# Delta rule: norms three blocks behind the projection in place of four, and two gate products moved ahead of the last two heads' turns

### What is the reference?

```python
qkv = modulate(x, norm1_g, sh1, sc1) @ w_in          # columns of q, k, v; the gate's columns as well
q, k, v = split(silu(conv3(qkv)))                    # 4 heads of 128 each
q = q * rsqrt(sum(q * q) + EPS) * 128 ** -0.5        # l2_normalize, by head
k = k * rsqrt(sum(k * k) + EPS)
...
a_mat = eye + beta * (k @ k.T) * decay_strict        # chunks of 64 tokens
w, u = triangular_solve(a_mat, [beta * exp(G) * k, beta * v])
# scan over the chunks, in two directions: u -= w @ S; o = q' @ S + aqk @ u; S = g * S + k'.T @ u
y = rms_norm(o, gdn_norm_g) * silu(gate)
```

### What was edited?

The squares, sums and roots of the norms run three products earlier (6, 7 and 8 behind), the normalisation three blocks behind. The first three sums use bank 6 alone, the attention's last tile is moved out of bank 7 after the first normalisation. The gate products of the first head are formed at the end of the projection stage, each in front of the turns of one of the last two v heads, into banks 2 and 3; the delta rule's stage keeps the other six, and ScalarE takes four gate copies in between its units in place of two.

```diff
+    sum_bank = lambda i: 6 if i < 2 else 6 + i % 2
+    e.gate_mm = e.keep_sem("gd_gatemm")
...
             def squares_sum(i):
                 s, n = ranges[norms[i][1]]
-                if i == 0:
+                if i == 3:
                     pe.wait_ge(s_cat, TL)
                 pe.wait_ge(s_sq, i + 1)
-                if i >= 2:
-                    pe.wait_ge(s_ln, i - 1)
-                nc.tensor.matmul(e.ps[:, 6 + i % 2, 0:n], e.const("ones"), sq[:, i % 2, 0:n], start=True, stop=True).then_inc(s_ss, 1)
+                if i >= 1:
+                    pe.wait_ge(s_ln, i if i < 3 else i - 1)
+                nc.tensor.matmul(e.ps[:, sum_bank(i), 0:n], e.const("ones"), sq[:, i % 2, 0:n], start=True, stop=True).then_inc(s_ss, 1)
...
-                if 0 <= i - 10 < len(norms):
-                    squares_sum(i - 10)
+                if 0 <= i - 7 < len(norms):
+                    squares_sum(i - 7)
...
-            v_tokens(NB - 2, 0, 3)
-            v_tokens(NB - 1, 0, 3)
+            loaded(6)
+            for g, turned in ((0, NB - 2), (1, NB - 1)):
+                pe.wait_ge(s_raw, NQ - 1 + g)
+                for k in range(KD):
+                    ins = nc.tensor.matmul(e.ps[:, 2 + g, :], w[:, 0, k, 0:P], e.hT[:, k, LC + 512 * g:LC + 512 * g + 512], start=(k == 0), stop=(k == KD - 1))
+                ins.then_inc(e.gate_mm, 1)
+                v_tokens(turned, 0, 3)
...
-                if 0 <= i - 9 < len(norms):
-                    square(i - 9)
-                if 0 <= i - 11 < len(norms):
-                    root(i - 11)
+                if 0 <= i - 6 < len(norms):
+                    square(i - 6)
+                if 0 <= i - 8 < len(norms):
+                    root(i - 8)
...
-                for t in range(max(2 * m - 1, 0), min(2 * m + 1, TL)):
+                for t in range(max(2 * m - 1, 0), min(2 * m + 1, TL - 1)):
                     attention_out(t)
...
-                if m >= 4:
-                    for i in range(raw_of(m - 5) if m > 4 else 0, raw_of(m - 4)):
+                if 3 <= m < 2 * GH + 3:
+                    for i in range(raw_of(m - 4) if m > 3 else 0, raw_of(m - 3)):
                         normalise(i)
+                        if i == 0:
+                            attention_out(TL - 1)
...
+    GATES_AT = (2, 5, 10, 15)
...
+    gate_bank = lambda g: 2 + g if g < 2 else 6 + g % 2
...
-            for h in range(GH):
+            for h in range(1, GH):
...
-                    if g >= 2:
+                    if g >= 4:
                         pe.wait_ge(gate_ev, g - 1)
                     for k in range(KD):
-                        i = KD * g + k
+                        i = KD * (g - 2) + k
...
-                if n == 4 or n == 13:
-                    gate_out(n // 13)
-            for g in range(2, 2 * GH):
+                if n in GATES_AT:
+                    gate_out(GATES_AT.index(n))
+            for g in range(len(GATES_AT), 2 * GH):
                 gate_out(g)
```

More of the change, by code:

```diff
@@ L812, in root @@
                     act.wait_ge(s_nrm, i - NI + 1)
-                nc.scalar.activation(inv[:, i % NI, 0:n], e.ps[:, 6 + i % 2, 0:n], ACT.Sqrt, bias=e.eps[:, 0:1]).then_inc(s_ln, 1)
+                nc.scalar.activation(inv[:, i % NI, 0:n], e.ps[:, sum_bank(i), 0:n], ACT.Sqrt, bias=e.eps[:, 0:1]).then_inc(s_ln, 1)
             act.wait_ge(s_var, 1)
@@ L994, in stage_gdn @@
     both = lambda name: [e.sem(f"gd_{name}{d}") for d in range(2)]
-    gate_mm, gate_ev, gate_st = e.sem("gd_gatemm"), e.sem("gd_gateev"), [e.keep_sem(f"gd_gatest{i}") for i in range(2)]
+    gate_bank = lambda g: 2 + g if g < 2 else 6 + g % 2
+    gate_mm, gate_ev, gate_st = e.gate_mm, e.sem("gd_gateev"), [e.keep_sem(f"gd_gatest{i}") for i in range(2)]
     turned, kt_tr = e.sem("gd_turned"), both("kttr")
@@ L1232, in _ @@
             n = 0
-            for h in range(GH):
-                if h % 2 == 0:
-                    pe.wait_ge(s_w[h // 2], 16 * 4)
+            for h in range(1, GH):
+                if h == 2:
+                    pe.wait_ge(s_w[1], 16 * 4)
                 for r in range(2):
                     g = 2 * h + r
-                    if g >= 2:
+                    if g >= 4:
                         pe.wait_ge(gate_ev, g - 1)
                     for k in range(KD):
-                        i = KD * g + k
-                        ins = nc.tensor.matmul(ps[:, 6 + g % 2, :], w[:, h // 2, k, (h % 2) * P:(h % 2 + 1) * P],
+                        i = KD * (g - 2) + k
+                        ins = nc.tensor.matmul(ps[:, gate_bank(g), :], w[:, h // 2, k, (h % 2) * P:(h % 2 + 1) * P],
                                                hT[:, k, LC + 512 * r:LC + 512 * r + 512], start=(k == 0), stop=(k == KD - 1))
@@ L1339, in gate_out @@
                     act.wait_ge(gate_st[g % 2], 16 * (g // 2))
-                nc.scalar.activation(go[:, g % 2], ps[:, 6 + g % 2, :], ACT.Copy).then_inc(gate_ev, 1)
+                nc.scalar.activation(go[:, g % 2], ps[:, gate_bank(g), :], ACT.Copy).then_inc(gate_ev, 1)
                 act.wait_ge(gate_ev, g + 1)
```

### What did one profiled run look like?

The page is one execution under the profiler, slowest core; times in us unless marked ns, Lnnn a source line. Parts: engine busy times, 40 slices in busy tenths (PEclk is TensorE's granted clock), DMA queues, the critical chain, the costliest instruction groups (busy, mean ns, idle before and its releaser), DMA issues. The chain is left out here.

```text
span 3519.0 us, 38439 instructions
## 1 busy us (share of the span) xinstructions
PE 3257.9 (93%) x14240; PEld 1864.4 (53%) x14240; DVE 2241.1 (64%) x3666; ACT 905.9 (26%) x1793; POOL 842.3 (24%) x700
## 2 busy tenths in 40 slices
PE   7998999977996599999988999999899799999999
PEld 2446765546853233333334564355444688887443
DVE  4727844766465666666648778899476877776510
ACT  3006733433521111111113233233411222221000
POOL 0003410035700011010001100143330566664000
PEclk9999999988997799999999999999999899999999
DMA  7400000034343588888854032212312112221600
GB/s 265 172 0 25 1 14 24 25 110 113 97 156 158 186 337 347 338 348 338 322 194 149 30 71 93 66 63 73 134 41 103 60 67 72 72 72 69 254 24 36
DMA packets 204827, 450.59 MB, mean 128 GB/s; under 512 B 73449, under 2 KB 111497, under 8 KB 191953
## 3 DMA queue, kind: packets, MB, share of 16 engines
q1 hardware_dynamic: 195218, 416.67, 33.0%
q0 software_dynamic: 8272, 29.38, 2.8%
q10 hardware_dynamic: 1152, 2.10, 0.2%
HBM read 392.03 MB, written 54.89 MB: 127 GB/s over the span
## 5 line engine op out<-in xcount | busy, mean ns | idle before, releaser
L3976 PE MATMUL psum<-arena 128*128 128x256 f32 x2156 | 479.7, 384 | 20.4 <-ACT arena L4063 15.3
L3976 PEld LDWEIGHTS psum<-arena 128*128 128x128 f32 x2156 | 412.7, 192 | 87.4 <-ACT arena L4063 22.5
L2045 PE MATMUL psum<-arena 128*64 128x512 f32 x896 | 395.6, 599 | 1.1 <-ACT arena L2126 1.1
L2046 PE MATMUL psum<-arena 128*64 128x512 f32 x896 | 395.6, 599 | 0.0
L2045 PEld LDWEIGHTS psum<-arena 128*64 128x64 f32 x896 | 120.7, 138 | 247.1 <-issue 242.1
L4301 PE MATMUL psum<-arena 128*128 128x512 f32 x512 | 221.8, 595 | 7.8 <-DMA arena<-hid_scratch 7.8
L2075 PE MATMUL psum<-arena 128*128 128x512 f32 x512 | 227.5, 601 | 1.1 <-ACT arena L2163 1.1
L771 PE MATMUL psum<-arena 128*128 128x512 f32 (+1 forms) x512 | 198.3, 540 | 1.1 <-PEq L486 1.1
L3327 POOL TENSOR_SCALAR arena<-arena 128x128 f32<-128x128 f32 (+7 forms) x64 | 112.9, 1776 | 339.6 <-DVE arena L3363 339.6
L3237 PE MATMUL psum<-arena 128*128 128x512 f32 x400 | 183.8, 602 | 3.5 <-ACT arena L3299 3.2
L500 POOL TENSOR_TENSOR arena<-arena 128x1280 f32<-128x1280 f32 x32 | 93.0, 2906 | 369.5 <-DVE arena L618 369.5
(11 more groups left out here) (620 smaller groups left out, 5933.6 us busy)
## 6 DMA issues: line engine op xcount, KB each, us to landing
arena<-in_w_gate_dram SPq DMA_DIRECT2D x32, 2048.0 KB, 9.5
arena<-in_w_up_dram SPq DMA_DIRECT2D x32, 2048.0 KB, 15.0
arena<-in_w_down_dram SPq DMA_DIRECT2D x32, 2048.0 KB, 13.2
arena<-in_w_mod_dram SPq DMA_DIRECT2D x11, 2048.0 KB, 8.1
arena<-gd_rows SPq DMA_DIRECT2D x56, 256.0 KB, 4.1
hid_scratch<-arena SPq DMA_DIRECT2D x21, 512.0 KB, 2.8
arena<-in_w_in_dram SPq DMA_DIRECT2D x5, 2048.0 KB, 18.5
arena<-in_w_ffn_gate_dram SPq DMA_DIRECT2D x5, 2048.0 KB, 8.6
```

What stands on the lines that cost most here:

```text
L2045: nc.tensor.matmul(ps[lo, bank, :], left[:, k], right["gate"][:, k], start=first and k == 0, stop=last and k == 3, skip_group_check=not first)
L2046: ins = nc.tensor.matmul(ps[hi, bank, :], left[:, k], right["up"][:, k], start=first and k == 0, stop=last and k == 3, skip_group_check=no ...
L3976: ins = nc.tensor.matmul(out, l[:, k], r[:, k], start=first and k == 0, stop=k == 1, skip_group_check=not first)
```

### How fast was the old version?

| what | value |
|---|---|
| time, median of 3 runs | 3520.12 us (3517.25 to 3521.46) |
| profiled execution, span from first to last instruction | 3519.0 us |
| mean granted TensorE clock (share of full speed) | 0.966 |
| TensorE matmul, busy | 3257.9 us (93%) |
| VectorE, busy | 2241.1 us (64%) |
| ScalarE, busy | 905.9 us (26%) |
| GpSimd, busy | 842.3 us (24%) |

### What happened to the run time?

The kernel needs nearly the same time, 0.16% more.

| what | before | after |
|---|---|---|
| time, median of 20 runs each | 3519.57 us | 3524.65 us |
| range of the runs | 3515.85 to 3524.47 us | 3518.72 to 3534.93 us |
| ratio after / before, 95% interval | | 1.0016 (1.0010 to 1.0023) |
| profiled execution, span | 3519.0 us | 3521.0 us |
| projection stage, first matmul to the delta rule's first matmul | 254.3 us | 256.8 us |

The changed kernel is slower, by 0.16%, some 5 us. The last two rows are differences of start times in the timelines. The two touched stages together lost 3.5 us in the profiled execution; the stage ahead of them, which the change does not touch, was 2.4 us longer there, and later stages were shorter, so the spans alone say less than the stages.

A forecast was written before the change was run, and what follows sets the result against it. TensorE's order bounds the projection, VectorE's late normalisations its tail, VectorE's inverses the delta rule's loop start; +2.5 us in the projection and -4.7 us in the delta rule give about 2 us faster, 3518 us, 8 in 10 between 3512 and 3523.5.

The forecast's parts named there:

- The front loses 3.5 us net, the stage ends 2.5 us later: Projection: one bank for three sums brings waits of about 3 and 2 us; the old 1.48 us wait goes.
- The table load is part of the first wait: Projection's front: the first wait, about 3 us, is a copy, a square, a table load (1.28 us) and a root.
- The late normalisations leave the tail and the gate products take their room: Projection's tail: two gate products, about 14 us, replace the last normalisations; the last copy ends about 1 us earlier.
- In the delta rule 4.7 us are won: 3.7 us of VectorE's wait for the eighth gate product, 1 us by a warm TensorE: Delta rule: VectorE's 3.71 us wait in its inverse chain vanishes; warm TensorE may give 1 us at the stage's start.
- The strongest way to the other side: Loop after the inverses: held by something other than VectorE's chain, 4.7 us not passed on, ScalarE stalls; about 3524 us.

### Why was the prediction wrong?

The change made the kernel slower by 0.16% (3524.65 against 3519.57 us, ratio 1.0016, interval 1.0010 to 1.0023). The main cause is the one bank for the first three sums of squares: TensorE, which sets the projection's end, waits 3.09 and 1.88 us there for ScalarE's root. With nothing changed but a second bank for the second sum, both waits vanished, the projection stage took 251.4 in place of 256.8 us, and the kernel took 3515.22 us, ratio 0.9984 (0.9976 to 0.9993) to the kernel before. Leaving out either half of the change also takes the loss away (3520.15 us, ratio 0.9994, without the early gate products; 3520.66 us, ratio 1.0002, without the earlier norms), but only the second bank keeps the whole change and makes it faster than the kernel before. What the change won elsewhere was meant to cover the loss, and did not: in the delta rule 4.7 us were forecast to be won, and the stage took 1.0 us longer.

- *The front loses 3.5 us net, the stage ends 2.5 us later.* Right in idle time: waits of 3.09 and 1.88 us against an old one of 1.48 us are 3.5 us, and the projection stage took 2.5 us longer (256.8 against 254.3 us). It left out what a wait does to the clock. In one profile with the same two waits (a kernel that differs only in when a later copy is taken) the granted clock was 0.88 and 0.78 over the two stretches of 15 us around them, between 1.00, the 2.4 GHz level, and 0.50, the 1.2 GHz level, and the stage took 261.5 us, 4.7 us more again. With the waits filled by matmuls that nobody reads the clock stayed at 1.00 and the kernel took 3521.77 us, ratio 0.9994 (0.9985 to 1.0003), although the stage was as long as in the changed kernel's profile. So in one execution idleness cost 4.7 us on top of its own length. The 0.22% between the two ratios, 7.7 us, points the same way, but it is uncertain by about half of itself, and that all of it is clock isn't shown. How often the clock falls behind such a wait can't be told: it did in one of the three profiles with the two waits, and in one of the two with the old wait of 1.48 us. The Trainium skill, in "TensorE: Matmul & The Clock Gate", under "What's actually happening", says that the idle engine's clock is gated to half and that activity lifts the gate; the traces agree, with matmuls of 3.44 in place of 1.86 us behind an idle 3.09 us.
- *The table load is part of the first wait.* Right: 1.28 us in the trace. The Trainium skill, in "ScalarE activation tables: per-element evaluation and per-set limits", under "What a function is on this engine", gives 1283 ns for the load between two functions of different sets; the trace agrees.
- *The late normalisations leave the tail and the gate products take their room.* Right. With the norms moved and the gate products left where they were, the projection stage took 249.2 us; the two products brought it to 256.8 us. Where the norms stayed four blocks behind, the products cost nothing of note (256.0 us, 1.7 us of it clock behind the old wait), since TensorE had been waiting for VectorE there.
- *In the delta rule 4.7 us are won: 3.7 us of VectorE's wait for the eighth gate product, 1 us by a warm TensorE.* This is the step that failed. The wait vanished (3.71 to 0.17 us) and TensorE began the stage at the full clock (its first two matmuls took 1.10 in place of 2.04 us), but the stage took 248.8 us in place of 247.8 us. What was won was lost ahead of the wait, in the same chain: the first group's inverses ended 73.6 us after the stage's start in place of 70.1 us. Of these 3.5 us, 1.6 us are a later start: two stores of diagonal blocks took 2.31 and 1.53 us to issue on SyncE's queue in place of 0.5 us, the rows for the next units stand behind them, and GpSimd, which masks these rows, waited 9.93 in place of 6.33 us for them. The other 1.9 us are a longer chain: three of VectorE's small operations, which lay beside GpSimd's masks, took 1.2 to 1.3 us in place of some 0.2 us, where one did before. Eight kernels were profiled: before, changed and six variants. In the six with the early gate products the stage took 246.1 to 248.8 us, 247.4 us in the mean; in the two without it took 247.8 and 246.8 us. The move of the gate products is worth nothing there.
- *The strongest way to the other side.* It was named and is what came: the 4.7 us not passed on, the loss in front staying, about 3524 us. The stated range, 3512 to 3523.5 us, ended just short of it, and the reason given for it was off: the loop was still held by VectorE's chain (TensorE waited 5.24 us for it at the first step), which had been pushed back, and the stalls were not ScalarE's.

What stays open is why the block stores issue more slowly with the early gate products. It is not the third gate copy: taken three units earlier, one store still took 1.42 us, and the time stayed at 3524.62 us. Two things go along with it in each of the eight profiles. ScalarE issues three gate stores of 256 KB before or amid the block stores in the six kernels with the early products, one in the two without. And fetches of instructions (one of 16 KB, one of 8 KB) fall 24 to 30 us after the stage's start, amid the block stores, in the six, and 36 to 40 us after it, behind the stores, in the two. The changed kernel's DMA view for 758 to 762 us lists them beside the stores' own queue (packets, MB, share of the 16 engines):

```profile
q1 hardware_dynamic: 2138, 0.27, 43.9%
q10 hardware_dynamic: 143, 0.26, 20.5%
q8 instruction: 1, 0.02, 1.7%
q14 instruction: 1, 0.01, 0.5%
```

That either is the cause was not tried.

### What carries over to other kernels?

Before a consumer is moved closer to its producer, count the buffers between them: a sum that must wait for the root of the sum before it has no slack at all, and on the engine that sets the stage's end such a wait is paid in full and sometimes again in clock. A wait that is taken away from an engine's chain is won only if the rest of the chain stays as it was; here the queue that feeds the chain delivered later, and the chain began later and ran slower beside another engine's work. When the halves of a change meet at one place, as norms and gate products do at the tail, time each half alone: the norms alone and the gates alone took as long as the kernel before within the scatter (ratios 0.9994 and 1.0002), both together 0.16% longer.

### What did the runs show of the hardware that was not expected?

- TensorE's granted clock fell behind idle times of 3.09 us (means of 0.88 and 0.78 over the two stretches of 15 us around it) and of 1.48 us (a product of 5.39 in place of 3.70 us) in a stage in which it had been busy for some 70 us and more. In profiles of other kernels it held at 1.00 behind the same waits.
- Issuing the same 64 KB store on SyncE's queue took 0.5 us or up to 2.31 us, and what stood behind it in that queue was issued later by as much.
- Small operations of VectorE (128 x 30 to 128 x 84 elements) took 1.2 to 1.3 us in place of some 0.2 us where GpSimd masked tiles of 128 x 512 elements at the same time, in each of the eight profiles.
